# A depthwise convolution's taps divided between TensorE and VectorE, and exp tables prepared inside the key loop

**Profile.** How to read it: one execution, slowest core, us unless ns; L and a number is a source line. 1 busy time by engine, 2 the same in 40 slices (tenths; PEclk the granted TensorE clock), 3 DMA queues, 4 the chain that set the end, 5 groups by cost and what they waited for, 6 DMA issues and landing times.

```text
span 7286.6 us, 91547 instructions; the slowest of 8 cores (7198.3 to 7286.6 us)
## 1 busy us (share of the span) xinstructions
PE 4928.1 (68%) x27718; PEld 2483.1 (34%) x28008; DVE 2801.4 (38%) x4426; ACT 2385.8 (33%) x4467; POOL 1093.7 (15%) x947
## 2 busy tenths in 40 slices
PE   2477827777756777688833788177777467776888
PEld 1133312454423434333321233024554234432333
DVE  2312216555445444223224122165554454442222
ACT  4023322455522444312131133224554134441111
POOL 3100010000011111134332000100000111112333
PEclk9899968666666666689956999686666666666777
DMA  8211161100131000533364110611000410006232
GB/s 185 58 38 35 34 156 38 46 24 24 36 87 45 30 30 27 104 111 121 99 153 90 41 41 29 154 38 46 24 24 33 94 35 30 30 24 147 93 99 84
DMA packets 425296, 480.46 MB, mean 66 GB/s; under 512 B 93680, under 2 KB 375536, under 8 KB 422256
## 3 DMA queue, kind: packets, MB, share of 16 engines
q1 hardware_dynamic: 360096, 418.23, 18.7%
q0 software_dynamic: 64720, 56.37, 5.5%
HBM read 413.46 MB, written 117.44 MB: 73 GB/s over the span
## 4 chain that ended last, share of the span: by engine, by line
PE 46%; DVE 21%; DMA 11%; issue 9%; ACT 6%; POOL 4%; DVEq 1%; SPq 1%; another core or an unknown queue 0%; ACTq 0%; POOLq 0%
PE ps L352 45%; DVE W L379 9%; DVE W L361 8%; POOL W L361 4%; ACT W L358 3%; DMA W<-na_tab 3%; DMA W<-x_d 2%; ACT BIG L358 2%; DMA W<-x 2%; DMA WB<-w_in 2%; DVE BIG L365 1%; PE psT L355 1%; DVE BIG L361 1%; ACT L358 1%; DMA W<-rope_c 1%
## 5 line engine op out<-in xcount | busy, mean ns | idle before, releaser
L352 PE MATMUL ps<-HTB,WB 128*128 128x512 bf16 (+1 forms) x6703 | 1680.1, 409 | 759.2 <-DMA HTB<-hT_d 297.3
L358 ACT ACTIVATE W<-ps 128x512 f32<-128x512 f32 (+3 forms) x1164 | 667.6, 583 | 2474.2 <-PE ps L352 2244.3
L361 POOL TENSOR_TENSOR W<-W 128x256 bf16<-128x256 f32 (+3 forms) x526 | 527.1, 1002 | 5318.3 <-DVE W L361 1679.5
L352 PEld LDWEIGHTS ps<-HTB,WB 128*128 128x128 bf16 x6848 | 709.8, 105 | 1694.0 <-issue 1213.7
L352 PE MATMUL ps<-BIG 128*128 128x512 bf16 (+2 forms) x5212 | 1076.7, 340 | 183.3 <-DVE W L361 113.2
L379 DVE RECIPROCAL W<-W 128x512 f32<-128x512 f32 (+1 forms) x261 | 840.0, 3218 | 760.1 <-ACT W L358 758.6
L358 ACT ACTIVATE BIG<-ps 128x384 bf16<-128x384 f32 (+2 forms) x2080 | 890.3, 482 | 457.7 <-PE ps L352 451.3
L352 PE MATMUL ps<-W,BIG 64*128 64x128 bf16 x6112 | 791.4, 296 | 13.8 <-DVE W L370 13.7
L352 PEld LDWEIGHTS ps<-BIG 128*128 128x128 bf16 x5276 | 509.3, 113 | 632.2 <-issue 361.8
L352 PE MATMUL ps<-WB,HTB 128*128 128x512 bf16 (+1 forms) x2114 | 553.2, 422 | 206.8 <-DVE BIG L376 101.1
L352 PE MATMUL ps<-BIG,W 128*128 128x65 bf16 x4000 | 383.8, 235 | 295.5 <-DVE W L361 145.0
(11 more groups left out here) (52 smaller groups left out, 2478.7 us busy)
## 6 DMA issues: line engine op xcount, KB each, us to landing
HTB<-hT_d SPq DMA_DIRECT2D x112, 1024.0 KB, 6.7
Y_d<-WB SPq DMA_DIRECT2D x48, 1024.0 KB, 5.6
BIG<-Y_d SPq DMA_DIRECT2D x48, 1024.0 KB, 11.7
W<-x SPq DMA_DIRECT2D x64, 512.0 KB, 4.4
W<-x_d SPq DMA_DIRECT2D x64, 512.0 KB, 5.0
WB<-w_in POOLq DMA_DIRECT2D x30, 1024.0 KB, 28.0
W<-na_tab SPq DMA_DIRECT2D x100, 256.0 KB, 5.5
hT_d<-W SPq DMA_DIRECT2D x68, 256.0 KB, 3.1
```

What stands on the lines that cost most here:

```text
L352: S.op("pe", lambda e: e.matmul(out, lhsT=lhsT, rhs=rhs, start=start, stop=stop), rd, wr)
L358: S.op("act", lambda e: e.activation(out=out, in_=in_, func=func, **kw), rd, wr)
L361: S.op(eng, lambda e: e.tensor_tensor(out=out, in0=in0, in1=in1, op=op), rd, wr)
```

**Old kernel.**

- time, median of 2 runs: 7246.97 us (7223.93 to 7270.02)
- profiled execution: 7288.28 us, span 7286.6 us
- spans of the 8 cores: 7198.3 to 7286.6 us
- busy share: PE 68%, DVE 38%, ACT 33%, POOL 15%
- chain that ended last, by engine: PE 46%, DVE 21%, DMA 11%, issue 9%, ACT 6%

**Computes.**

```python
def depthwise_conv(x, w, b):
    y = lax.conv_general_dilated(
        x, w[:, None, :].astype(x.dtype), window_strides=(1,),
        padding=[(CONV_K // 2, CONV_K // 2)],
        dimension_numbers=('NWC', 'WIO', 'NWC'),
        feature_group_count=x.shape[-1])
    return y + b

def conv_branch(u_glu, u_gate, conv_w, conv_b, ln_g, ln_b, w_proj):
    a = u_glu[..., :D_CONV] * jax.nn.sigmoid(u_glu[..., D_CONV:])
    a = depthwise_conv(a, conv_w, conv_b)
    a = jax.nn.silu(layer_norm(a, ln_g, ln_b))
    return (a * jax.nn.silu(u_gate)) @ w_proj
...
        (a_glu, a_gate, nq, nk, nv, n_gate, wq, wk, wv, w_gate, merge) = jnp.split(
            h @ w_in[l], SPLIT_POINTS, axis=-1)
...
        o_na = neighbourhood_attention(
            rms_norm(split_heads(nq, NA_HEADS), na_q_norm[l]),
            rms_norm(split_heads(nk, NA_HEADS), na_k_norm[l]),
            split_heads(nv, NA_HEADS), nk_c, nv_c, na_rpb[l])
        o_wa = window_attention(
...
        y = merge_branches(a_glu, a_gate, o_na, n_gate, o_wa, w_gate, merge,
...
        x_new = x + gate * y
```

**Modification.** 18 taps a group stay on TensorE; VectorE adds the other 13, one fused multiply-add each, into the fp32 tile that ScalarE evicted. The bf16 copy for the statistics is made by GpSimd from that tile in place of a second eviction. Only 18 of 31 diagonals are built in each group's place. The fp32 tile has one region for each group. The 50 pieces of the exp tables are no longer made ahead of the key loop, but 7 after each of its blocks.

```diff
-                for k in range(31):
+                for k in range(18):
                     ts("dve", dgs[:, j, k, :], ident32, convw[:, j * 31 + k:j * 31 + k + 1], None,
                        ALU.mult, None, [R_c, R_small], [R_dgs])
...
+            R_v32j = [Region("v32_%d" % j) for j in range(4)]
+            NPE = 18
...
-                    for k in range(31):
-                        mm(ps[pi][:, 0:n], dgs[:, j, k, :], Ab[:, j, a0 + k:a0 + k + n], k == 0, k == 30,
+                    for k in range(NPE):
+                        mm(ps[pi][:, 0:n], dgs[:, j, k, :], Ab[:, j, a0 + k:a0 + k + n], k == 0, k == NPE - 1,
                            [R_dgs, R_A], [R_ps[pi]])
-                    act(v32[:, j, 0:n], ps[pi][:, 0:n], AF.Identity, [R_ps[pi], R_small], [R_v32],
+                    act(v32[:, j, 0:n], ps[pi][:, 0:n], AF.Identity, [R_ps[pi], R_small], [R_v32j[j]],
                         bias=cvec[:, j:j + 1])
-                    act(v16[:, j, 0:n], ps[pi][:, 0:n], AF.Identity, [R_ps[pi], R_small], [R_v16],
-                        bias=cvec[:, j:j + 1])
-                    act(sq16[:, j, 0:n], v32[:, j, 0:n], AF.Square, [R_v32], [R_sq16])
+                    for k in range(NPE, 31):
+                        stt("dve", v32[:, j, 0:n], Ab[:, j, a0 + k:a0 + k + n], convw[:, j * 31 + k:j * 31 + k + 1],
+                            v32[:, j, 0:n], ALU.mult, ALU.add, [R_A, R_small, R_v32j[j]], [R_v32j[j]])
+                    cp("pool", v16[:, j, 0:n], v32[:, j, 0:n], [R_v32j[j]], [R_v16])
+                    act(sq16[:, j, 0:n], v32[:, j, 0:n], AF.Square, [R_v32j[j]], [R_sq16])
...
                     tt("dve", t1[b2][:, 0:n], v32[:, j, 0:n], mean32[:, 0:n], ALU.subtract,
-                       [R_v32, R_mean], [R_t1[b2]])
+                       [R_v32j[j], R_mean], [R_t1[b2]])
...
+                prep_thunks = []
...
-                    for ty in range(5):
-                        for pc in range(10):
+                    def mk_piece(ty, pc):
+                        def f():
                             sb_i = pc % 4
                             dma("sp", sgt[sb_i], natab_in[l, ty][:, pc * 512:(pc + 1) * 512], [], [R_sgt[sb_i]])
                             act(tab16_f[:, pc * 512:(pc + 1) * 512], sgt[sb_i], AF.Exp, [R_sgt[sb_i]], [R_tab])
-                        dma("sp", etab_d[ty], tab16_f, [R_tab], [R_etab[ty]])
+                            if pc == 9:
+                                dma("sp", etab_d[ty], tab16_f, [R_tab], [R_etab[ty]])
+                        return f
+                    prep_thunks = [mk_piece(ty, pc) for ty in range(5) for pc in range(10)]
...
                     skew(items)
+                    for _ in range(7):
+                        if prep_thunks:
+                            prep_thunks.pop(0)()
+                while prep_thunks:
+                    prep_thunks.pop(0)()
```

**Estimate beforehand.** The prediction took VectorE's chain of fused multiply-adds to set the conv loop's pace. Its terms summed as 7247 + 390 (conv loop) - 40 (diagonals) - 70 (tables) = about 7530 us, range 7400 to 7680.

**Effect.** New time over old: 1.0441, so slower.

The kernel became slower: the ratio to the kernel before is 1.0441, 95% interval 1.0371 to 1.0512. The profiled run of the changed kernel took 7526.76 us, with spans of 7475.3 to 7525.2 us. By the ratio the time is 7247 x 1.0441 = 7566 us, so the forecast of 7530 us and its range of 7400 to 7680 us held.

What follows compares the result with a forecast made beforehand.

Steps and rivals of the forecast that it cites:

- The term for the conv loop: Conv loop: VectorE's chained fused operations set the pace, 44 us a block; 24 us more in 16.5 full-size blocks, +390 us.
- 2 for slow matmuls: Conv block: 2 us added to its 78 us for matmuls that run at 0.43 us after idle time.
- The term for the diagonals: Conv stage start: VectorE builds 52 fewer diagonals a layer while TensorE waits; 20 us a layer, -40 us in all.
- The term for the tables: Neighbourhood stage: TensorE's wait before the keys shrinks some 80 us a layer, key-loop stalls cost 45; -70 us net.
- The way to the other side: Fused operations at 0.63 us without gaps, tables costing nothing back: about 7245 us; within 2% 0.11, faster 0.03.

Runs made afterwards that it cites:

- run 7382: The whole change, but VectorE's 13 taps go in turn to two fp32 tiles, joined by one addition: 7382.4 us, one run, block 75.2 / 75.1 us.

**Why the prediction was right.**

**The main cause is the pace of VectorE.** Each channel group of a 512-token block puts 13 fused multiply-adds in a row on VectorE, each updating one fp32 tile. They take 11.02 us (0.85 us from start to start), 44 us for the four groups; before the change TensorE did all 31 taps of the four groups in 27 us. Only TensorE's taps for the later groups run beside them, and those are done early: the layer norm needs all four groups and stands in the queues ahead of the next block, so TensorE then idles 31.06 us. So a block went from 57.0 to 83.9 us. Three runs show that it is this: with the taps divided and the tables left in their old place the block took the same 83.9 us and the ratio to the kernel before was 1.064; with 5 instead of 13 taps on VectorE, and every hand-over between the engines kept, it took 59.9 us in layer 0 and 57.9 us in layer 1 and the ratio was 0.9895; and with the 13 taps spread over two accumulators, so that an operation started every 0.67 us, it took 75.2 us.

**The term for the conv loop was right in kind and too small.** The prediction let VectorE set the pace and added the rest of the block to its 44 us: 78 us, and 2 for slow matmuls. It was set at +24 us a block of full size, +390 us in all. Measured on one core were +26.7 us in the mean, taken for all 16 blocks, and +22.7 us for the context block, 16 x 26.7 + 22.7 = 450 us. Of what was missed, 4.3 us a block is a queue: ScalarE squares a group, which waits for VectorE's last tap, ahead of the eviction of the next group, so VectorE stood 1.40 to 1.46 us before each chain but the first. With the evictions issued ahead the block fell to 79.6 us. The other miss is the context block, counted as half of a full one. There a chain of 13 operations over half the columns took 7.54 us against 11.02, so much more than half: part of each operation's time doesn't depend on its size. Of the 2 us for slower matmuls some 1.3 were there: from the statistics to the next block's first taps two blocks took 30.1 and 30.2 us, against 28.6 and 29.1 before.

**The term for the diagonals was right.** The prediction let VectorE build 52 fewer diagonals a layer and took 20 us a layer for it. From its first diagonal to the end of its last, VectorE took 64.5 us before and 43.7 after in layer 0, and 65.9 and 45.6 in layer 1: 20.8 and 20.3 us less. TensorE's wait there went from 36.01 to 18.70 us in layer 0 and from 43.51 to 22.74 in layer 1. The time up to the first conv store says less, since it also holds what comes ahead: it changed by -4.9 and +11.5 us with one slower block in each, some 32 and 15 us given back, and in layer 0 VectorE had begun its diagonals 10.5 us earlier.

**The term for the tables was too small a gain.** The prediction let TensorE's wait ahead of the keys shrink and took something back for exp pieces that stall ScalarE's queue in the key loop: -70 us for both layers (a layer 80 us freed, 45 given back). The way from the last conv store to the first neighbourhood store became 62.5 and 52.9 us shorter, -115 us. TensorE's wait at the front fell by 96 us in layer 0 (123.24 to 27.04 us on the same core), more than 80; from its first key matmul to the first neighbourhood store it took 34 us more (334 to 368 us), less than 45. Alone, with the old conv code, the moved tables gave a ratio of 0.9835.

**The sum came out because the errors met.** The conv loop cost 60 us more than forecast and the two gains brought some 52 us more: 450 - 47 - 115 = +288 us against the +280 forecast. That so little was left between them is luck. This core's run grew by 246.6 us only, since stages that the change doesn't touch were some 40 us shorter in it: 18 us between the first and the last latent store of neighbourhood attention in layer 0 (granted clock 0.66, and 0.60 before), 14 us in that layer's merge. By the measured ratio the kernel takes 7566 us, 319 us more.

**The way to the other side was not there.** The prediction's way to no loss, 7245 us, took fused operations at 0.63 us without gaps and tables that cost nothing back. The operations started every 0.85 us, and the key loop took back 34 us. An interval of 0.67 us does exist, but only between operations that don't depend on each other, and even then the block took 75.2 us and the run 7382 us, beside 7247.6 to 7300.0 us before.

**The granted clock is not the cause.** A TensorE that waits 31 us in each block gets a lower granted clock, 0.79 instead of 0.93 between 600 and 700 us, and its eight statistics matmuls took 3.57 us at first instead of 1.89. The Trainium skill, page "TensorE: Matmul & The Clock Gate", section "HAM oscillation — how this bites in real kernels", says that idle gaps throw TensorE back to its slow clock. The trace agrees, with the 3.57 us behind the 31.06 us wait. But with matmuls that nobody reads put into the gap the clock was 0.90, the eight took 1.89 us in most blocks (2.94 and 3.06 in two), and a block still took 83.3 us.

**What to carry to other kernels.**

Work moved off a busy engine must be cheaper than the time that it frees, counted in the stage where it lands: 13 taps were worth 11.3 us a block on TensorE and cost 44 us on VectorE. With 5 taps on VectorE the two engines were level at 5.6 us a group, and the block was as long as with none; no split that was measured gained. Read the price of a chain from start to start of dependent operations, not from the duration of one, and split an accumulation in two before giving it up. When an in-order queue holds both a late consumer and an early producer, issue the producer first.

**What the hardware showed that was not expected.**

- Dependence between VectorE operations has a price here. The same fused operation on 128x512 fp32 started every 0.85 us when each needed the one before it, and every 0.67 us when it needed only the one before that, less than the 0.75 us that a single one is shown to last. The Trainium skill, page "VectorE: DVE Perf Modes", section "The DRAIN you can't avoid", tells that a semaphore after each of eight copies cost nothing against one after the last. That is no guide to operations that need each other's results: here the two orders differ by 0.18 us an operation, 21%.
- Halving the columns of a fused operation from 512 to 256 took it from 0.75 to 0.48 us only, and the chain of 13 from 11.02 to 7.54 us. The same page, section "The TRN2 errata — SBUF-src ops pay a fixed extra latency per instruction", says that each operation bears a fixed cost whatever its size, and the trace agrees.
- TensorE filled with useless matmuls (83% busy instead of 52%) hardly touched the VectorE chains: three of the four in a block took 11.02 us as without them, the fourth 11.18 to 11.34 us.
